# Block-wise triangular inversion in a two-block transformer kernel: levels that copy and move only the replaced half of the columns

## The diff under test

For lower-triangular levels only the first block of each pair of blocks of 2^lv columns is replaced, for upper-triangular levels only the second. The change writes, reads and copies only those 32 of 64 columns. The number of instructions is the same, and so are the waits. VectorE's predicated copies take 256 elements a partition in place of 512 at all levels; ScalarE's copies do so from level 2 on; TensorE's moving operands and outputs are 32 strided columns in place of 64, but for the first product of level 1. The mask table holds one value for each pair of blocks, repeated over the block by a stride of zero.

```diff
--- before.py
+++ after.py
@@ -106,8 +106,8 @@
     for lower in (True, False):
         for lv in range(6):
             b = 1 << lv
-            a, z = (rh, ch) if lower else (ch, rh)
-            levels.append(((a // (2 * b)) == (z // (2 * b))) & (a // b % 2 == 1) & (z // b % 2 == 0))
+            pair = np.tile(np.arange(HD // (2 * b)), 4)[None, :]
+            levels.append((rh // (2 * b) == pair) & (rh // b % 2 == int(lower)))
     out["levels"] = np.concatenate(levels, 1) * 1.0
     t = np.arange(SEQ)
     out["keep"] = np.tile(np.concatenate([t % CH != 0, t % CH != CH - 1])[None] * 1.0, (P, 1))
@@ -2912,6 +2912,9 @@
         def state_sum(a):
             return psum[half(a), 3:5, 0:P].rearrange("p d (c n) -> p d c n", c=2)
 
+        def blocks(buf, lv, low):
+            return buf.rearrange("p b (m w k) -> p b m w k", w=2, k=1 << lv)[:, :, :, 0 if low else 1, :]
+
         def pe_rwkv(l):
             pe = nc.tensor
             pe.wait_ge(rw_act, l + 1)
@@ -2984,10 +2987,15 @@
             def level(lv):
                 first, final = lv == 1, lv == 5
 
+                def columns(buf, low, whole):
+                    return buf if whole else buf.rearrange("p (m w k) -> p m w k", w=2, k=1 << lv)[:, :, 0 if low else 1, :]
+
                 def one(at, dst_bank, left, right, held, dd, a, j):
                     i = 8 * dd + 4 * a + j
-                    return pe.matmul(psum[at, dst_bank, j * HD:(j + 1) * HD], left[held, i, 0:HD], right[held, i, 0:HD],
-                                     start=True, stop=True)
+                    low = (dd == 0) if right is not rw_TT else (dd == 1)
+                    whole = first and right is rw_T
+                    return pe.matmul(columns(psum[at, dst_bank, j * HD:(j + 1) * HD], low, whole), left[held, i, 0:HD],
+                                     columns(right[held, i, 0:HD], low, whole), start=True, stop=True)
 
                 for dd in range(2):
                     if first:
@@ -3172,8 +3180,11 @@
                     if lv > 1:
                         act.wait_ge(rw_ZT, 10 * l + 2 * (lv - 2) + dd + 1)
                     bank = (4 if lv == 1 else 0) + 2 * dd
-                    act.copy(rw_Y[:, tiles_of(dd), :].rearrange("p (b i) n -> p b (i n)", b=2),
-                             psum[:, bank:bank + 2, 0:SEQ]).then_inc(rw_Yc, 1)
+                    dst = rw_Y[:, tiles_of(dd), :].rearrange("p (b i) n -> p b (i n)", b=2)
+                    src = psum[:, bank:bank + 2, 0:SEQ]
+                    if lv > 1:
+                        dst, src = blocks(dst, lv, dd == 0), blocks(src, lv, dd == 0)
+                    act.copy(dst, src).then_inc(rw_Yc, 1)
                 if lv < 3:
                     act_mix_split(3, halves=(lv - 1,))
             for s in range(4):
@@ -3272,20 +3283,22 @@
                     v.tensor_copy(rw_prior[:, dp, 0:3], pr_E1[:, dp, end::CH][:, 1:4])
 
             def lower(lv, low):
-                at = ((0 if low else 6) + lv) * HD
-                return T["levels"][:, at:at + HD].bitcast(U32).unsqueeze(1).unsqueeze(1).broadcast_to([P, 2, 4, HD])
-
-            def couple(buf, dd):
-                return buf[:, tiles_of(dd), 0:HD].rearrange("p (b i) n -> p b i n", b=2)
-
-            def banks(b, at=0):
-                return psum[:, b:b + 2, at:at + SEQ].rearrange("p b (i n) -> p b i n", i=4)
+                n = 4 * HD >> lv + 1
+                at = (0 if low else 252) + 256 - 2 * n
+                return T["levels"][:, at:at + n].bitcast(U32).unsqueeze(1).unsqueeze(3).broadcast_to([P, 2, n, 1 << lv])
+
+            def couple(buf, dd, lv, low):
+                return blocks(buf[:, tiles_of(dd), 0:HD].rearrange("p (b i) n -> p b (i n)", b=2), lv, low)
+
+            def banks(b, lv, low, at=0):
+                return blocks(psum[:, b:b + 2, at:at + SEQ], lv, low)
 
             v.wait_ge(rw_pool, 2 * l + 1)
             for dd in range(2):
                 v.wait_ge(rw_N, 2 * l + dd + 1)
-                v.copy_predicated(couple(rw_T, dd), lower(0, dd == 0), banks(2 * dd))
-                v.copy_predicated(couple(rw_TT, dd), lower(0, dd == 1), banks(2 * dd, SEQ)).then_inc(rw_built, 1)
+                v.copy_predicated(couple(rw_T, dd, 0, dd == 0), lower(0, dd == 0), banks(2 * dd, 0, dd == 0))
+                v.copy_predicated(couple(rw_TT, dd, 0, dd == 1), lower(0, dd == 1), banks(2 * dd, 0, dd == 1, SEQ))\
+                 .then_inc(rw_built, 1)
             dve_add()
             for m in range(8):
                 dp, a = divmod(m, 2)
@@ -3303,8 +3316,10 @@
                 for dd in range(2):
                     v.wait_ge(rw_ZT, 10 * l + 2 * (lv - 1) + dd + 1)
                     if lv < 5:
-                        v.copy_predicated(couple(rw_T, dd), lower(lv, dd == 0), banks(2 * dd)).then_inc(rw_Tn, 1)
-                    v.copy_predicated(couple(rw_TT, dd), lower(lv, dd == 1), banks(4 + 2 * dd)).then_inc(rw_Tn, 1)
+                        v.copy_predicated(couple(rw_T, dd, lv, dd == 0), lower(lv, dd == 0), banks(2 * dd, lv, dd == 0))\
+                         .then_inc(rw_Tn, 1)
+                    v.copy_predicated(couple(rw_TT, dd, lv, dd == 1), lower(lv, dd == 1), banks(4 + 2 * dd, lv, dd == 1))\
+                     .then_inc(rw_Tn, 1)
                 if lv == 1:
                     dve_mix_o(2)
                 if lv < 5:
```

## The computation

```python
def rwkv7_scan(r, k, v, kk, a, decay, reverse):
    ...
    def step(S, inp):
        r_t, k_t, v_t, kk_t, a_t, w_t = inp
        sa = jnp.einsum('bhvk,bhk->bhv', S, -kk_t)
        S = (S * w_t[:, :, None, :] + sa[..., None] * (kk_t * a_t)[:, :, None, :]
             + v_t[..., None] * k_t[:, :, None, :])
        return S, jnp.einsum('bhvk,bhk->bhv', S, r_t)

    S0 = jnp.zeros((b, h, n, n), jnp.float32)
    _, y = lax.scan(step, S0, xs, reverse=reverse)
    return jnp.moveaxis(y, 0, 1)
```

## Baseline

| | |
|---|---|
| time, median of 3 runs | 2005.81 us (2005.18 to 2010.62) |
| time of the profiled execution | 2009.35 us |
| its span | 2007.7 us, 35061 instructions |
| TensorE (PE) busy | 1955.0 us, 97% |
| TensorE weight loads (PEld) busy | 1681.5 us, 84% |
| VectorE (DVE) busy | 1423.6 us, 71% |
| ScalarE (ACT) busy | 1017.9 us, 51% |
| mean granted TensorE clock | 0.997 |
| instruction queue (q8) | 94 packets, 1.54 MB |
| share of L2989 in the chain that ended last | 2% |

### Its profile

How to read it: one execution, slowest core, us unless ns; L and a number is a source line. 1 busy time by engine, 2 the same in 40 slices (tenths; PEclk the granted TensorE clock), 3 DMA queues, 4 the chain that set the end, 5 groups by cost and what they waited for, 6 DMA issues and landing times.

```text
span 2007.7 us, 35061 instructions
## 1 busy us (share of the span) xinstructions
PE 1955.0 (97%) x14534; PEld 1681.5 (84%) x14534; DVE 1423.6 (71%) x2010; ACT 1017.9 (51%) x1177; POOL 36.8 (2%) x58
## 2 busy tenths in 40 slices
PE   9999999999999999999999989999999999989998
PEld 7999987777896777788899878888888899778887
DVE  5555556787887678877874876777777756867776
ACT  4444446566675767644452635444544443535443
POOL 1000000000000000000000000000000000100000
PEclk9999999999999999999999999999999999999999
DMA  8445524688323679645554113555455554104552
GB/s 284 167 157 174 198 86 185 256 313 345 117 106 114 265 267 368 242 172 187 188 196 161 61 66 120 186 187 187 166 189 188 189 189 147 64 4 174 187 188 111
DMA packets 42075, 358.93 MB, mean 179 GB/s; under 512 B 4831, under 2 KB 4975, under 8 KB 8160
## 3 DMA queue, kind: packets, MB, share of 16 engines
q1 hardware_dynamic: 38720, 341.96, 46.0%
q0 software_dynamic: 3232, 15.19, 2.4%
HBM read 356.01 MB, written 1.12 MB: 178 GB/s over the span
## 4 chain that ended last, share of the span: by engine, by line
PE 81%; DVE 9%; ACT 6%; DMA 2%; issue 1%; DVEq 1%; ACTq 0%; SPq 0%
PE psum L482 16%; PE psum L483 15%; PE psum L484 15%; PE psum L943 14%; PE psum L945 7%; DVE ring_lo L496 2%; PE psum L2989 2%; ACT ring_hi L490 1%; PE psum L770 1%; PE psum L1772 1%; DVE ring_lo L1177 1%; ACT ring_hi L1172 1%; PE psum L1785 1%; PE psum L1800 1%; DMA ring<-moe_w 1%
## 5 line engine op out<-in xcount | busy, mean ns | idle before, releaser
L943 PE MATMUL psum<-xT_both,ring_hi 128*128 128x512 f32 x1344 | 475.7, 395 | 1.6 <-DVE xT_both L553 1.6
L496 DVE TENSOR_TENSOR ring_lo<-ring,ring_hi 128x3072 fp32r<-128x3072 f32 (+1 forms) x118 | 391.8, 3320 | 78.6 <-ACT ring_hi L490 78.1
L945 PE MATMUL psum<-xT_both,ring_lo 128*128 128x256 f32 x1344 | 377.9, 281 | 0.0
L490 ACT CAST ring_hi<-ring 128x3072 fp32r<-128x3072 f32 (+1 forms) x118 | 321.0, 2722 | 77.1 <-DMA ring<-mix_w 74.4
L943 PEld LDWEIGHTS psum<-xT_both,ring_hi 128*128 128x128 f32 x1344 | 252.5, 188 | 60.5 <-issue 2.5
L484 PE MATMUL psum<-xT_both,ring_lo 128*128 128x256 f32 x960 | 269.8, 281 | 0.0
L945 PEld LDWEIGHTS psum<-xT_both,ring_lo 128*128 128x128 f32 x1344 | 254.7, 190 | 3.1
L1177 DVE TENSOR_TENSOR ring_lo<-ring,ring_hi 128x2048 fp32r<-128x2048 f32 x86 | 195.8, 2288 | 45.9 <-ACT ring_hi L1172 45.9
L995 ACT COPY scratch<-psum 128x512 f32<-128x512 f32 x84 | 49.3, 587 | 274.9 <-PE psum L945 274.6
L484 PEld LDWEIGHTS psum<-xT_both,ring_lo 128*128 128x128 f32 x960 | 180.3, 188 | 0.0
L1172 ACT CAST ring_hi<-ring 128x2048 fp32r<-128x2048 f32 x86 | 162.5, 1904 | 16.1 <-DMA ring<-moe_w 15.9
(11 more groups left out here) (499 smaller groups left out, 3776.8 us busy)
## 6 DMA issues: line engine op xcount, KB each, us to landing
ring<-ff_w SPq DMA_DIRECT2D x88, 1536.0 KB, 6.4
ring<-moe_w SPq DMA_DIRECT2D x94, 1024.0 KB, 6.7
ring<-mix_w SPq DMA_DIRECT2D x20, 1536.0 KB, 6.5
ring<-dil_qk SPq DMA_DIRECT2D x23, 1024.0 KB, 4.8
ring<-proj_w SPq DMA_DIRECT2D x16, 1024.0 KB, 4.9
ring<-dil_v SPq DMA_DIRECT2D x8, 1536.0 KB, 6.4
ring<-sb_w SPq DMA_DIRECT2D x8, 1536.0 KB, 7.9
scratch<-rel_dram POOLq DMA_DIRECT2D x16, 384.0 KB, 4.7
```

The lines of the kernel that those rows point to most:

```text
L490: nc.scalar.copy(ring_hi[:, s, 0:floats], ring[:, s, 0:floats]).then_inc(high_ready, 1)
L496: nc.vector.tensor_tensor(ring_lo[:, s, 0:floats], ring[:, s, 0:floats], ring_hi[:, s, 0:floats].bitcast(F32), ALU.subtract).then_inc(low_ ...
L943: nc.tensor.matmul(psum[:, bank, :].rearrange("p (w n) -> p w n", w=2), ring_hi[:, s, cols], xT_both[:, :, k, :], start=(k == 0), stop=False)
L945: last = nc.tensor.matmul(psum[:, bank, 0:SEQ], ring_lo[:, s, cols], xT_hi[:, k, :], start=False, stop=(k == KC - 1))
```

## A guess before measuring

The prediction took instruction supply to TensorE to pace levels 2 to 5, 15 us a layer unchanged; savings ahead of the first stop and behind the last summed to 2.5 us a layer, 5 us in all: 2000.8 us, range 1996.5 to 2004.5.

## Measured

New time over old: 1.0032, so close to no change.

| | before | the change |
|---|---|---|
| median, 8 runs each | 2007.61 us (2004.58 to 2010.62) | 2015.43 us (2009.78 to 2018.47) |
| ratio | | 1.0032, 95% interval 1.0021 to 1.0042 |
| profiled execution | 2009.35 us | 2011.43 us |
| its mean granted TensorE clock | 0.997 | 0.992 |

A forecast was written before the change was run, and what follows sets the result against it.

The forecast's parts named there:

- its ways to the other side: Level stage: short strided pieces at half rate, 2008 us; or stops shrinking with the products, 1997 us; no separate chances given.
- a kernel slower by over 0.3%: Whole kernel: the outcome of a slower time, chance 0.05, beside 0.57 for within 0.3% and 0.38 for faster.
- Much lies behind instruction supply: Levels 2 to 5: four restart intervals of TensorE, 15 us a layer, should stay; shorter work inside only lengthens stops.
- 0.6 us a layer from narrower products: Behind the last stop in each layer: TensorE's products that move 32 columns save some 0.6 us.
- 0.27 us off each predicated copy: VectorE, level stage: each predicated copy, 0.61 us back to back at 512 elements, gets 0.27 us shorter.
- 1.1 us a layer: Level 0, ahead of the first stop: four predicated copies save 4 x 0.27 = 1.1 us.
- The strongest way to the other side: VectorE and TensorE: short strided pieces at half rate, nothing shrinks, 1 us a layer lost, 2008 us; no separate chance.
- 3.7 us forecast for them: Copies, each layer: level 0 saves 1.1 us; behind the last stop, predicated copies 0.5 us and ScalarE's a quarter microsecond.

## Looking back

### Why the forecast of a faster kernel was wrong

**What was missed: TensorE's clock.** The forecast took away time for shorter copies and products, 5 us in all, and took the full clock for granted: no term of its sum or of its ways to the other side spoke of it. This is the step that failed and the main cause; a kernel slower by over 0.3% had a chance of 0.05. With 32 columns in place of 64 moving through each product the granted clock falls to 0.50 for stretches of the levels and of the chunk steps behind them. Narrowing only the products, with the copies left alone, took the kernel to a ratio of 1.0035 and mean clocks of 0.988 to 0.994; narrowing only the copies gave 0.9989 and 0.997 to 0.999; the change itself 1.0032 and 0.989 to 0.994. The cost is read where the clock fell. In the profiled execution of the change the 864 records of the second layer's levels took 27.63 us, against 23.98 us in the kernel with only the copies narrowed (3.7 us), and the chunk steps behind them 20.88 us against 17.63 (3.2 us). The first layer's levels took 24.98 against 24.46 us (0.5 us). Together 7.4 us, where those two profiled executions differ by 6.7 us (2011.43 and 2004.72). The eight runs of the change order themselves roughly the same way: the one at clock 0.994 took 2009.78 us, those at 0.989 took 2018.47 and 2018.13 us.

**What the engine did before the clock fell.** In the second layer of the change TensorE stopped for 1.80 and 1.76 us with nothing to release it, between products of 32 columns on quarters of its array, and the clock fell within about 1.5 us of each restart. Before the change it made stops of 1.78 and 1.80 us at the same places, between products of 64 columns, and kept 1.00 throughout. The products behind the stop aren't needed for the fall: in one trace, with only the products narrowed, the clock stood at 0.50 from 1764.00 to 1764.50 us, and TensorE restarted only at 1764.55. Nor does the length of the stop decide alone: with 32 contiguous columns the clock fell behind a stop of 1.25 us. While it was down, TensorE was busy by the profile in 4.00 of 4.00 us, so the busy share shows nothing of it. The Trainium skill says, under "TensorE: Matmul & The Clock Gate", section "What's actually happening", that the clock is gated by how busy the engine was recently and that the full rate is what activity earns. The two kernels agree in direction; its table ties the fall to an idle window, and here the same idle time led to a fall in one kernel and not in the other.

**How long the low clock lasted, and what it cost where.** Once down, the clock stayed at 0.50 until shortly before 1768 us, fell again after the second stop and lasted to about 1788 us, 8.5 us into chunk steps that the change doesn't touch. Inside the levels a fall can cost little, since they wait for instructions anyway: in the first layer 216 records took 7.35 us, nearly all at the low clock, where 128 take about 3.7 us at full clock with their stop, which makes about 6.2 us for 216 (an estimate from those intervals), and the whole stretch lost 0.5 us. In the second layer, where the low clock lasted longer, the levels lost 3.7 us and the chunk steps 3.2 us.

**"Much lies behind instruction supply": this held.** The forecast was that TensorE stops because its instructions arrive too slowly, and that it restarts every 3.5 to 4.0 us whatever is made shorter between the stops. With only the copies narrowed the restarts are 3.70, 3.47, 3.83 and 3.68 us apart, and with 32 contiguous columns 3.71, 3.46, 3.83 and 3.45, all at full clock. The Trainium skill, "Runtime: NRT & Kernel Launch", section "Instruction fetch mechanics", gives a refill in blocks of 256 instructions; the trace agrees, 128 matmul records and 128 weight loads between restarts and 16 KB to a packet. The page calls the crossing mostly hidden, and here TensorE stops for up to 1.8 us a block. That the stops are instruction supply is still inferred from this spacing; no run with fewer instructions tested it.

**"0.6 us a layer from narrower products": nothing that shows.** At full clock the first layer's levels took 24.46 us with 32 contiguous moving columns and 24.46 us with 64, both with the short copies, and 128 records kept the engine busy for 2.23 against 2.25 us. The forecast scaled a product by its columns, though no row showed one of 32.

**"0.27 us off each predicated copy": only for blocks of four and more.** The copies of levels 2 to 5, whose pieces are four elements and longer, went from about 0.61 to 0.34 us apart. At levels 0 and 1, where the pieces are one and two elements long, 256 elements still took 0.57 us, so that the four copies of level 0 took 2.46 us in place of 2.56. The forecast put 1.1 us a layer on just these. The strongest way to the other side had named half rate for short strided pieces on VectorE and TensorE, with a loss of 1 us a layer. Half rate held for the copies of levels 0 and 1, which gained almost nothing by it and lost nothing; on TensorE it didn't show, with 129 strided records in 1.99 us and 127 contiguous ones in 2.07 us. All copies together gave about 2.2 us in the kernel with only them narrowed (ratio 0.9989 to 2006.60 us, interval 0.9979 to 0.9999), against 3.7 us forecast for them.

**What stays open.** That the narrow products bring the clock down is shown; how they and the stops work together isn't. A kernel with filler products added to the change held the clock at 1.00 in both layers, but there the columns were put back and the stops were gone as well. Why an execution keeps its clock in one layer and loses it in the other isn't settled either: with 32 contiguous columns it held in the first layer and fell in the second. A small price of the strides isn't excluded. With contiguous columns the ratio was 1.0013 (1.0001 to 1.0025) against the change's 1.0032 (1.0021 to 1.0042), and those runs show less time at the low clock, so the difference may be the clock again.

### What to carry to other kernels

Before making TensorE's work narrower in a stretch where it already stops for something else, ask whether the clock survives: work that costs no time there may be what keeps the clock up, and part of the price falls on the code behind it. Ask first what paces the stretch. Evenly spaced stops that nothing releases, with the same number of instructions between them, are a sign that smaller instructions won't help; here, at full clock, neither shorter copies nor narrower products moved them. Whether fewer instructions would wasn't tried. And a copy that skips pieces saves its share only if the pieces are long enough: here four elements of 4 bytes were, one and two weren't.

### What the hardware showed that was not expected

- TensorE showed 100% busy at a granted clock of 0.50 for 4 us at a stretch and more; with 32 contiguous columns the chain has 19.68 us of products without a stop, in levels that took 28.98 us in place of 24.46.
- The granted clock fell inside a stop, with only the products narrowed: 0.50 from 1764.00 to 1764.50 us, with TensorE idle until 1764.55.
- Halving the moving columns of 64x64 float32 products from 64 to 32 saved no time that shows at full clock: 2.25 and 2.23 us busy for 128 records.
- VectorE's predicated copies of 256 elements slow down for short pieces. Three of level 1 and then two of level 2, in the kernel with only the copies narrowed (start us, us of one):

```profile
1177.73 0.75 DVE L3319 COPY_PREDICATED scratch<-tab_sb,psum 128x256 f32<-128x256 uint32 x1 [0.99 <-PE psum L2997]
1178.28 0.78 DVE L3321 COPY_PREDICATED scratch<-tab_sb,psum 128x256 f32<-128x256 uint32 x1
1178.87 0.77 DVE L3319 COPY_PREDICATED scratch<-tab_sb,psum 128x256 f32<-128x256 uint32 x1
...
1182.23 0.44 DVE L3319 COPY_PREDICATED scratch<-tab_sb,psum 128x256 f32<-128x256 uint32 x1 [0.37 <-PE psum L2997]
1182.57 0.42 DVE L3321 COPY_PREDICATED scratch<-tab_sb,psum 128x256 f32<-128x256 uint32 x1
```

  The size is the same, only the blocks are longer: 0.75 to 0.78 us each at level 1, with starts 0.55 to 0.59 us apart, and 0.42 to 0.44 us at level 2, with starts 0.34 us apart. The Trainium skill, "SBUF — State Buffer", section "Door 1: The DMA port swizzle (why `[64,N]` ≈ `[32,N]`)", states lines of 16 bytes in SBUF, full bandwidth for accesses that stay in a line and a penalty for each that crosses to a new one. Blocks of four float32 elements are 16 bytes, and the step between levels 1 and 2 agrees. The page asks for at least two accesses to a line, and pieces of two elements have them and were slow all the same, so the rule as it stands doesn't give the times. The copies read short pieces of PSUM too, and a mask that is repeated over the block; no run parts these from the pieces written in SBUF.
